# Recording a second scan later and spreading two decay exponentials in the recurrent stage of a hybrid decoder layer

### Which function is being tuned?

```
def causal_depthwise_conv(x, w, b):          # y_t = b + sum_k w[k] * x_{t-k}
    T = x.shape[1]
    xp = jnp.pad(x, ((0, 0), (CONV_WIDTH - 1, 0), (0, 0)))
    y = b
    for k in range(CONV_WIDTH):
        s = CONV_WIDTH - 1 - k
        y = y + w[k] * xp[:, s:s + T]
    return y

def rg_lru(x, w_ra, b_ra, w_ri, b_ri, lam):  # 8 blocks of 256 channels
    xb = x.reshape(B, T, N_RNN_BLOCKS, RNN_BLOCK)
    gate_r = jax.nn.sigmoid(jnp.einsum('btnc,ncd->btnd', xb, w_ra).reshape(B, T, D_RNN) + b_ra)
    gate_i = jax.nn.sigmoid(jnp.einsum('btnc,ncd->btnd', xb, w_ri).reshape(B, T, D_RNN) + b_ri)
    log_a = LRU_C * gate_r * jax.nn.log_sigmoid(lam)
    a = jnp.exp(log_a)
    mult = jnp.sqrt(-jnp.expm1(2.0 * log_a))
    mult = jnp.where((jnp.arange(T) == 0)[None, :, None], 1.0, mult)
    u = mult * gate_i * x
    ...                                      # h_t = a_t h_{t-1} + u_t
    return h

z = h @ w_in + b_in
xr, gr, q, k, v, ga, mg = jnp.split(z, [...], axis=-1)
hr = rg_lru(causal_depthwise_conv(xr, conv_w, conv_b), w_ra, b_ra, w_ri, b_ri, lam)
y_a = (hr * jax.nn.silu(gr)) @ w_rnn_out
```

### What does the change do?

In a round, the scan of the odd tile is recorded later on VectorE: behind the convolution of the next odd tile and behind the first of the two gated outputs. `decay` no longer records its two exponentials, but hands them back; `gates` records one of them behind every third gate group that follows, and those left over at the end. The roots and scans still come after all exponentials of the block. No arithmetic changes.

```
         def decay(ft):
+
             f2 = ft % 2
-            u = ti[f2][:, 0:W]
+            u, t, a = ti[f2][:, 0:W], tr[f2][:, 0:W], a2[:, f2, 0:W]
             stt(u, u, 1.0, xc[:, f2, 0:W], ALU.add, ALU.mult)
-            t = tr[f2][:, 0:W]
-            act(a2[:, f2, 0:W], t, AF.Exp, scale=cl[:, ft:ft + 1], bias=cl[:, ft:ft + 1])
-            act(t, t, AF.Exp, scale=hcl[:, ft:ft + 1], bias=hcl[:, ft:ft + 1])
+            return [lambda: act(a, t, AF.Exp, scale=cl[:, ft:ft + 1], bias=cl[:, ft:ft + 1]),
+                    lambda: act(t, t, AF.Exp, scale=hcl[:, ft:ft + 1], bias=hcl[:, ft:ft + 1])]
 
         def gates(nb, between):
 
             k = 0
+            exps = []
             for f2 in range(2):
                 for gi in range(2):
                     for cs, n in chunks_m:
                         gate_group(nb, f2, gi, cs, n)
                         k += 1
-                        if k % 3 == 0 and between:
-                            between.pop(0)()
-                decay(2 * nb + f2)
+                        if k % 3 == 0:
+                            if between:
+                                between.pop(0)()
+                            if exps:
+                                exps.pop(0)()
+                exps.extend(decay(2 * nb + f2))
             while between:
                 between.pop(0)()
+            for f in exps:
+                f()
...
             conv(2 * nb + 2)
             first_column()
             scan(2 * nb)
-            scan(2 * nb + 1)
             xr_tile(2 * nb + 3)
             conv(2 * nb + 3)
             load_wg(nb + 1)
             gr_tile(2 * nb)
+            scan(2 * nb + 1)
             gr_tile(2 * nb + 1)
```

### What did one profiled run look like?

How to read it: one execution, slowest core, us unless ns; L and a number is a source line. 1 busy time by engine, 2 the same in 40 slices (tenths; PEclk the granted TensorE clock), 3 DMA queues, 4 the chain that set the end, 5 groups by cost and what they waited for, 6 DMA issues and landing times.

```text
span 2497.8 us, 32837 instructions; the slowest of 8 cores (2489.4 to 2497.8 us)
## 1 busy us (share of the span) xinstructions
PE 2336.3 (94%) x11560; PEld 1076.2 (43%) x11560; DVE 1316.6 (53%) x1719; ACT 841.6 (34%) x1355; POOL 173.6 (7%) x316
## 2 busy tenths in 40 slices
PE   1689999899989999999999999989999999999996
PEld 1444444444444444444445444334444444444443
DVE  3545665678764445411485556567777342111176
ACT  2326566655561013201000465665566100100100
POOL 0000000001100000010000000001100000100100
PEclk9799999999999999999999999999999999999998
DMA  7144433244337887674866434324343896654562
GB/s 175 45 81 75 77 65 60 48 73 70 68 57 197 223 200 170 137 122 84 198 233 142 82 63 77 64 47 75 70 76 60 211 228 127 110 96 77 87 227 102
DMA packets 93519, 279.72 MB, mean 112 GB/s; under 512 B 29336, under 2 KB 40344, under 8 KB 80928
## 3 DMA queue, kind: packets, MB, share of 16 engines
q0 software_dynamic: 44928, 160.45, 38.2%
q1 hardware_dynamic: 48144, 116.65, 13.6%
q10 hardware_dynamic: 288, 0.52, 0.1%
HBM read 388.71 MB, written 37.75 MB: 171 GB/s over the span
## 4 chain that ended last, share of the span: by engine, by line
PE 75%; DVE 12%; ACT 5%; issue 4%; DMA 3%; SPq 1%; DVEq 0%; ACTq 0%; POOL 0%; POOLq 0%
PE ps L427 74%; DVE s_all L415 6%; ACT s_all L401 4%; DVE s_all L937 3%; DMA s_all<-w_o 2%; DMA s_all<-sink_rows 1%; DVE s_all L411 1%; DVE s_all L478 1%; DVE s_all L418 1%; ACT L384 1%; SPq L548 1%; DMA s_all<-s_all 0%; PE ps L651 0%; PE ps L492 0%; DVEq L204 0%
## 5 line engine op out<-in xcount | busy, mean ns | idle before, releaser
L427 PE MATMUL ps<-s_all 128*128 128x512 bf16 (+6 forms) x11288 | 2308.1, 374 | 60.9 <-ACT s_all L401 20.2
L427 PEld LDWEIGHTS ps<-s_all 128*128 128x128 bf16 (+3 forms) x11288 | 1048.8, 99 | 1314.5 <-issue 228.7
L401 ACT ACTIVATE s_all<-ps,s_all 128x512 f32<-128x512 f32 (+4 forms) x540 | 292.9, 609 | 938.0 <-PE ps L427 769.1
L415 DVE SCALAR_TENSOR_TENSOR s_all<-s_all 128x1040 f32<-128x1040 f32 (+4 forms) x312 | 440.2, 1412 | 128.5 <-ACT s_all L401 110.0
L401 ACT ACTIVATE s_all<-s_all 128x512 f32<-128x512 f32 (+6 forms) x373 | 286.6, 779 | 351.3 <-DVE s_all L1129 248.3
L415 DVE SCALAR_TENSOR_TENSOR s_all<-s_all,ps 128x512 f32<-128x512 f32 x128 | 87.5, 686 | 539.3 <-PE ps L427 538.5
L401 ACT ACTIVATE s_all<-ps 128x512 bf16<-128x512 f32 (+3 forms) x392 | 211.5, 609 | 347.8 <-PE ps L427 323.1
L415 DVE SCALAR_TENSOR_TENSOR s_all<-ps,s_all 128x512 f32<-128x512 f32 (+3 forms) x276 | 192.1, 723 | 92.6 <-PE ps L427 45.7
L404 DVE TENSOR_TENSOR s_all<-s_all 128x512 bf16<-128x512 f32 (+3 forms) x266 | 178.6, 685 | 88.1 <-ACT s_all L401 62.2
L436 POOL DMA_DIRECT2D s_all<-w_in x196 | 111.0, 567 | 1592.1 <-PE ps L427 1544.4
L748 DVE TENSOR_TENSOR s_all<-s_all 128x1024 bf16<-128x1024 bf16 x124 | 85.5, 689 | 111.4 <-ACT s_all L401 111.1
(11 more groups left out here) (18 smaller groups left out, 114.4 us busy)
## 6 DMA issues: line engine op xcount, KB each, us to landing
s_all<-w_in POOLq DMA_DIRECT2D x196, 512.0 KB, 5.8
s_all<-x SPq DMA_DIRECT2D x32, 1024.0 KB, 8.0
s_all<-w_attn_out POOLq DMA_DIRECT2D x32, 512.0 KB, 6.1
s_all<-w_rnn_out POOLq DMA_DIRECT2D x32, 512.0 KB, 6.1
r_s<-s_all SPq DMA_DIRECT2D x16, 1024.0 KB, 5.7
s_all<-w_o POOLq DMA_DIRECT2D x32, 512.0 KB, 8.9
s_all<-r_s SPq DMA_DIRECT2D x16, 1024.0 KB, 6.6
out<-s_all SPq DMA_DIRECT2D x15, 1024.0 KB, 4.9
```

The source lines that it names most:

```text
L401: P.op("act", lambda e: e.activation(out=out, in_=in_, func=func, **kw), rd, wr)
L415: P.op("dve", lambda e: e.scalar_tensor_tensor(out=out, in0=a, scalar=s, in1=b, op0=op0, op1=op1), rd, [out])
L427: P.op("pe", lambda e: e.matmul(out, lhsT=lhsT, rhs=rhs, start=start, stop=stop), [lhsT, rhs], [out], signal=stop)
```

### How fast was the old version?

| | before |
|---|---|
| median of the runs | 2497.35 us |
| profiled execution, its own time | 2499.42 us |
| its span on the slowest core | 2497.8 us |
| PE busy, share of the span | 2336.3 us, 94% |
| DVE busy, share of the span | 1316.6 us, 53% |
| ACT busy, share of the span | 841.6 us, 34% |
| chain that ended last: PE, DVE, ACT | 75%, 12%, 5% |
| one round, pass 0 (546.46 to 581.69 us): PE, DVE, ACT busy of 35.23 us | 32.52, 26.34, 20.17 us |
| one round, pass 1 (1712.50 to 1745.10 us): PE, DVE, ACT busy of 32.60 us | 31.34, 25.98, 18.99 us |

### What was predicted before the run?

TensorE was taken to bound the recurrent stage. Waits of 18.7 us for the cast and 10 us for ScalarE, at most 30 us in all, were taken as 27 us off 2497.35: 2470.5 us, range 2464 to 2482 us.

### Faster or slower?

The kernel now needs 1.3% less time.

The changed kernel takes 2468.6 us, the median of its runs, beside 2498.38 us for the kernel before on the same chips: a ratio of 0.9869, with a 95% interval of 0.9852 to 0.9885. In some runs of either kernel one die was disturbed and its cores granted a lower clock; the ratios here leave those runs out, and the medians of the kernels do not.

The account below looks back on a forecast made before the run.

Parts of the forecast that it names:

- The premise under it: Recurrent stage: TensorE is busy for all but two or three microseconds of every round, so only its waits can be won.
- The stages behind keep the gain: Stages after the recurrent one: they are TensorE-bound as well and should keep the gain.
- The cast, expected to be released in all fourteen rounds: Head of each round: TensorE's wait for the cast ending VectorE's second convolution should vanish, 18.7 us over both passes.
- The waits for ScalarE, of which 10 us were counted as removed: First pass only: TensorE waits 13.2 us, in fifteen waits, for ScalarE to free gate banks; 10 us should go.
- the 1.6 us that the forecast let stay: First pass: about 1.6 us of the 13.2 us of waits for ScalarE precedes the first gates and stays.
- VectorE and ScalarE, said to fit well inside a round: Every round: both engines keep all their work, which fits well inside a round.
- new waits: Some short waits remain or open anew, so 27 us is taken instead of at most 30 us.
- The danger named beforehand: Scan between the gated outputs delays the second's evictions; TensorE waits over a microsecond longer in fourteen rounds, about 2515 us.

### Why was the prediction right in size and partly wrong in its reasons?

The forecast was 2470.5 us, a gain of 27 us; the measured median is 2468.6 us, and the ratio of 0.9869 stands for 33 us. The total held. The premise under it did not: that TensorE bounds the recurrent stage, and that each of its waits there can be taken away by itself.

**The main cause.** In the kernel before, a round of the recurrent stage was bound by a ring of dependent work on VectorE and ScalarE, and not by TensorE's own work: the round took 35.23 us, and TensorE needs 31.42 us for it once it waits for nobody. The change takes the odd tile's scan, about 3.8 us, out of that ring. Four rows of the timeline of the kernel before are two corners of the ring, the one wait between them, and its closing (start us, us, engine, instruction, idle before it and what ended that):

```profile
549.35 3.77 ACT L401 ACTIVATE s_all<-ps,s_all 128x512 f32<-128x512 f32 x8 [0.77 <-DVE s_all L415]
554.40 0.55 ACT L401 ACTIVATE s_all<-ps,s_all 128x346 f32<-128x346 f32 x1 [1.28 <-PE ps L427]
...
560.63 1.24 DVE L415 SCALAR_TENSOR_TENSOR s_all<-s_all 128x1040 f32<-128x1040 f32 x1 [6.16 <-ACT s_all L401]
...
584.58 3.77 ACT L401 ACTIVATE s_all<-ps,s_all 128x512 f32<-128x512 f32 x8 [0.77 <-DVE s_all L415]
```

At 549.35 us ScalarE gets a free scratch tile, evicts the second half of the second gated output and starts the tanhs of the next gates. After the last tanh, at 560.63 us, VectorE can form the odd tile's decay product; it then works through a convolution, two scans, a second convolution and the first gated output in one row. Only that frees the scratch tile, at 584.58 us. The two legs are 11.28 us and 23.95 us, together the 35.23 us of the round. Two legs of any repeating chain add up to its round, so the sum alone proves nothing; it is a ring because hardly anything in it waits for something else: VectorE has no listed wait from 560.63 to 584.58 us, and ScalarE one, 1.28 us for a projection of TensorE. In the changed kernel the legs run from 541.13 to 552.52 us (11.39) and on to 572.55 us (20.03), together 31.42 us: VectorE's leg is 3.92 us shorter, about the scan with its product and copy. ScalarE now stands 2.64 us for TensorE in its leg, and TensorE for nobody: TensorE has become the bound.

Three runs bear this out. With the scan moved only as far as behind the second convolution, still ahead of the first gated output, the cast came as early as in the change, and yet a round kept its length, 35.26 us in the first pass and 32.68 us in the second: the scan was still in the ring. (The kernel took 2508.85 us, longer than before, because TensorE's clock fell in five rounds, which cost about 8 us.) With the scan moved as in the change and nothing else, the kernel took 2467.98 us, a ratio of 0.988 to the kernel before: most of the gain. With two more scratch tiles alone, which cut the ring at ScalarE's wait, the round fell to 33.91 us and the kernel to 2487.6 us; what was left is another ring, through the cast, for which TensorE still waited 1.36 us.

The gain adds up from rounds: 35.23 - 31.42 = 3.81 us in seven rounds of the first pass, 26.7 us, and 32.67 - 31.3 = 1.4 us in seven of the second, 9.6 us: 36 us. The last pair of tiles and what follows it add some 4 us on core 3, where the gates of the second pass's first round run 31.2 us earlier (1653.09 instead of 1684.30 us). The stages behind keep the gain, as forecast: core 3's span falls by 39.8 us, from 2497.8 to 2458.0 us. The kernel's time is that of its slowest core and falls by less: measured again, the ratio of 0.9855 to 2501.42 us is 36 us, and the first, 0.9869, is 33 us. In the first, the slowest core was one with a lower clock:

```profile
core 3: 2458.0 us, clock 0.986
...
core 5: 2467.9 us, clock 0.981
```

The second pass gains less because there TensorE's own 31.3 us took over as the bound sooner.

**The cast, expected to be released in all fourteen rounds.** Right in effect: TensorE's waits for it are gone. But its 18.7 us were not a separate price. The run with the early cast and the scan still in the ring had no wait for the cast and was not faster; TensorE waited 2.4 to 2.8 us per round of the first pass for ScalarE instead.

**The waits for ScalarE, of which 10 us were counted as removed, partly through the spread of the exponentials.** The waits went, from 13.2 us to 2.1 us; the 1.6 us that the forecast let stay did stay, though behind the first three gate groups and not ahead of the first gates. But the step failed in its attribution. With the spread alone, and the scan where it was, the kernel took 2506.73 us, 0.3% more than before: the 0.49 us waits behind the exponentials went, and the waits for the cast grew from 9.9 to 17.3 us in the first pass and from 8.8 to 14.0 us in the second. The spread lengthens ScalarE's leg of the ring by 0.75 us in the second pass, some 5 us in seven rounds; some 3 us more is a lower clock of TensorE in two of them, whose matmuls took 32.93 us instead of 31.34 us. In the second pass of the kernel before, ScalarE's rows from the freed scratch tile to the last tanh are these:

```profile
1715.47 3.58 ACT L401 ACTIVATE s_all<-ps,s_all 128x512 f32<-128x512 f32 x6 [0.76 <-DVE s_all L415]
...
1718.91 2.60 ACT L401 ACTIVATE s_all<-s_all 128x1024 f32<-128x1024 f32 x2
...
1721.42 2.98 ACT L401 ACTIVATE s_all<-ps,s_all 128x512 f32<-128x512 f32 x5
```

With the spread alone they are:

```profile
1711.92 4.74 ACT L401 ACTIVATE s_all<-ps,s_all 128x512 f32<-128x512 f32 x8 [0.76 <-DVE s_all L415]
...
1718.63 0.69 ACT L401 ACTIVATE s_all<-ps,s_all 128x512 f32<-128x512 f32 x1 [1.98 <-PE ps L427]
1719.22 1.23 ACT L401 ACTIVATE s_all<-s_all 128x1024 f32<-128x1024 f32 x1
1720.35 1.25 ACT L401 ACTIVATE s_all<-ps,s_all 128x512 f32<-128x512 f32 x2
```

Before, the pair of exponentials filled the time in which ScalarE would have stood waiting for a projection; spread, ScalarE idles those 1.98 us, and one exponential stands ahead of the last two tanhs. The odd decay product then starts 9.79 us after the freed scratch tile instead of 9.04 us (1711.92 to 1721.71 us, 1715.47 to 1724.51 us). The Trainium skill says in "TensorE: Matmul & The Clock Gate", under "Architectural detail: the array is 16× 32×32, not 1× 128×128", that ScalarE and VectorE take their queues strictly in order; these rows agree, the two tanhs at 1720.35 us come only after the exponential that was recorded ahead of them. Once the scan has left the ring, the ring no longer decides in the second pass and the spread does no harm there (rounds of 31.08 us in both traces, with the spread and without); in the first it takes a wait of 0.49 us and the pacing behind it off TensorE, 0.97 us per round by the traces. The times do not resolve it: the ratio is 0.9855 (0.9837 to 0.9873) with the spread and 0.988 (0.9863 to 0.9897) without.

**VectorE and ScalarE, said to fit well inside a round.** Their busy time does, 26.34 and 20.17 us of 35.23. But this was the step that hid the cause: the two together filled the ring, one after the other.

**The size.** The listed waits, 2.72 us in a round of the first pass, came to less than the 3.81 us that a round lost. The rest, 1.10 us, stood in the rows as busy time: TensorE counts 32.52 us busy in a round before and 31.42 us after, for the same work. It is pacing too short to be listed. TensorE's weight loads after each wait for a gate bank in the kernel before show it:

```profile
558.43 0.13 PEld L427 LDWEIGHTS ps<-s_all 128*128 128x128 bf16 x2 [0.31 <-issue]
558.87 21.07 PEld L427 LDWEIGHTS ps<-s_all 128*128 128x128 bf16 x115 [0.31 <-issue]
```

Gate groups of two matmuls start 0.44 us apart, with weight loads of 0.13 us and gaps of 0.31 us: they come at the pace of ScalarE's evictions (seven of them in 3.17 us), and the gaps are counted as busy matmul time. The forecast's two items, 18.7 and 10 us, make 28.7 us, where it says at most 30; it then came down to 27 us for new waits, when it should have added for the pacing. That the total still came near was partly luck. The listed waits go only as far as the ring gets shorter, and here the 3.92 us that left VectorE's leg just covered all that TensorE stood in a round, 2.72 us listed and 1.10 us not. With a shorter scan, by these numbers, some of the listed waits would have stayed.

**The danger named beforehand,** that the scan between the two gated outputs would delay the second one's evictions and stall TensorE: it did not come. The second output's products wait for the scan, but the gates' banks do not; TensorE shows no listed wait in the round from 541.13 to 572.55 us.

### What carries over to other kernels?

Where the busiest engine has the same small wait in every round, follow the ring that returns to the same instruction one round later, through the engines that are only half busy: if hardly anything in it waits for something outside, its length is the round, and the listed waits are merely what the busiest engine has left over. Moving work gains if it leaves the ring, up to the next bound, and nothing if it only changes places within it. Busy shares do not show a ring; the way from an instruction to its own repetition, cut at the waits between engines, does.

### What did the runs show of the hardware?

A wait of a few microseconds can cost TensorE more than itself. In the run with the scan behind the second convolution but ahead of the first gated output, TensorE had stood for 2.79 us when it went on at 554.56 us; its granted clock was 1.00 up to 555.50 us and 0.50 of full speed, the lower of its two levels (1.2 of 2.4 GHz), from 556 to 559 us, and the 44 matmuls took 8.58 us instead of 6.91 us. After a wait of 2.44 us, at 591.51 us, the clock stayed at 1.00; after one of 2.43 us, at 626.77 us, it was the slow case again, with 8.44 us. So the length of the wait alone did not decide it. The Trainium skill, "TensorE: Matmul & The Clock Gate", section "Part 1: The HAM clock gate (the "warmup" mystery)", says that the clock has these two levels and depends on how busy the engine has lately been; the stretch at 0.50 and the stretches at 1.00 agree. The kernel before, with waits of at most 1.7 us in its rounds, kept 1.00 over the first pass's rounds (480 to 735 us), and had 0.50 from 735.8 to 738.6 us, behind a wait of 2.97 us at the last pair of tiles.

The clock can also fall with no wait in front. In the profiled execution of the changed kernel core 5 shows a granted clock of 0.81, neither of the two levels, from 491.2 to 496.1 us, after TensorE had worked without a listed wait since 478.28 us; core 3 had 1.00 there. The trace of core 5 has eleven such stretches, 52 us together. An estimate from these numbers, 52 x 0.19, puts the loss at about 10 us; core 5 took 2467.9 us here and 2458.4 us when the kernel was measured again, with no such stretch. What brings them on is not shown.
